# The weight loads of the experts in another order on the Sync queue

### Which function is being tuned?

```python
# exp_w1: (1, 32, 1024, 2048), exp_w2: (1, 32, 1024, 1024)
def _moe(h, router_w, router_b, w1, b1, w2, b2):
    logits = (h @ router_w + router_b).astype(jnp.float32)
    top_val, top_idx = lax.top_k(logits, TOP_K)
    gate = jax.nn.softmax(top_val, axis=-1)
    comb = jnp.sum(jax.nn.one_hot(top_idx, N_EXPERTS, dtype=jnp.float32) * gate[..., None],
                   axis=-2).astype(h.dtype)
    out = jnp.zeros_like(h)
    for e in range(N_EXPERTS):
        gu = h @ w1[e] + b1[e]
        g_lin, up = jnp.split(gu, 2, axis=-1)
        g_lin = jnp.minimum(g_lin, SWIGLU_LIMIT)
        up = jnp.clip(up, -SWIGLU_LIMIT, SWIGLU_LIMIT)
        act = (up + 1.0) * (g_lin * jax.nn.sigmoid(SWIGLU_ALPHA * g_lin))
        out = out + comb[..., e:e + 1] * (act @ w2[e] + b2[e])
    return out

def reference(...):
    ...
        x = x + _moe(h2, router_w[i], router_b[i], exp_w1[i], exp_b1[i], exp_w2[i], exp_b2[i])
        hp = _rmsnorm(x, ple_norm_g[i])
        x = x + jax.nn.sigmoid(hp @ ple_gate_w[i]) * (p[i].astype(x.dtype) @ ple_proj_w[i])
    return _rmsnorm(x, final_g)
```

### What was edited?

For every pair of experts the loop now issues the lower rows of the next even expert ahead of units 5 to 11 of the odd expert before it, and the lower rows of the next odd expert ahead of units 4 to 11 of the even one. The order is thus L(e+1), H(e), D(e), L(e+2), H(e+1), D(e+1), where L are the lower rows, H the upper rows and D the down rows. Up to D(2) the order of the loads is the one of before. The buffers, the waits of each load and the bytes are the same, and the last loads are H(31) and D(31) as before. VectorE computes a second loop count.

```diff
--- before.py
+++ after.py
@@ -106,7 +106,7 @@
         small = sb("small", [P, 8])
         least = sb("least", [P, NT])
         gsum = sb("gsum", [P, NT])
-        pairs = sb("pairs", [P, 1], i32)
+        pairs = sb("pairs", [P, 2], i32)
 
 
         sgT = ring[:, 8:10, :].rearrange("p a (c s) -> p (a c) s", s=S)
@@ -344,64 +344,63 @@
             sp.wait_ge(*done("pe", "logits"))
             load_row(1, 4, odd_unit[4], odd_in[4])
 
-            for u in (0, 2):
-                sp.wait_ge(ring_used[u + 1], 1)
-                load_rows(2, u)
-            sp.wait_ge(ring_used[5], 1)
-            load_row(1, 5, ring[:, 5, :], ring_in[5])
-            sp.wait_ge(ring_used[7], 1)
-            load_rows(1, 6)
-            for u in (8, 10):
-                sp.wait_ge(ring_used[u + 1], 1)
-                load_down(1, u)
-            for u in (0, 2):
-                sp.wait_ge(odd_used[u + 1], 1)
-                load_odd_rows(3, u)
-            sp.wait_ge(odd_used[4], 1)
-            load_row(3, 4, odd_unit[4], odd_in[4])
-            for e in (2, 3):
-                sp.wait_ge(ring_used[5], e)
-                if e == 2:
-                    load_rows(2, 4)
-                else:
-                    load_row(3, 5, ring[:, 5, :], ring_in[5])
-                sp.wait_ge(ring_used[7], e)
+            def low_even(e, turn):
+                for u in (0, 2):
+                    sp.wait_ge(ring_used[u + 1], turn)
+                    load_rows(e, u)
+
+            def low_odd(e, turn):
+                for u in (0, 2):
+                    sp.wait_ge(odd_used[u + 1], turn)
+                    load_odd_rows(e, u)
+                sp.wait_ge(odd_used[4], turn)
+                load_row(e, 4, odd_unit[4], odd_in[4])
+
+            def high_even(e, turn):
+                for u in (4, 6):
+                    sp.wait_ge(ring_used[u + 1], turn)
+                    load_rows(e, u)
+                for u in (8, 10):
+                    sp.wait_ge(ring_used[u + 1], turn)
+                    load_down(e, u)
+
+            def high_odd(e, turn):
+                sp.wait_ge(ring_used[5], turn)
+                load_row(e, 5, ring[:, 5, :], ring_in[5])
+                sp.wait_ge(ring_used[7], turn)
                 load_rows(e, 6)
                 for u in (8, 10):
-                    sp.wait_ge(ring_used[u + 1], e)
+                    sp.wait_ge(ring_used[u + 1], turn)
                     load_down(e, u)
+
+            low_even(2, 1)
+            high_odd(1, 1)
+            low_odd(3, 1)
+            high_even(2, 2)
             sp.wait_ge(*done("dve", "pairs"))
             n_pairs = sp.value_load(pairs[0:1, 0:1], min_val=E // 2, max_val=MAXIT // 2)
+            last_pair = sp.value_load(pairs[0:1, 1:2], min_val=E // 2 - 1, max_val=MAXIT // 2 - 1)
             e_reg = sp.alloc_register("pair_of_experts")
-            with sp.Fori(2, n_pairs) as j:
+            with sp.Fori(1, last_pair) as j:
                 sp.reg_alu(e_reg, j, E // 2 - 1, ALU.bitwise_and)
+                sp.reg_alu(e_reg, e_reg, 1, ALU.logical_shift_left)
+                sp.reg_alu(e_reg, e_reg, 1, ALU.add)
+                e_before = sp.snap(e_reg, min_val=1, max_val=E - 1)
+                sp.reg_alu(e_reg, j, 1, ALU.add)
+                sp.reg_alu(e_reg, e_reg, E // 2 - 1, ALU.bitwise_and)
                 sp.reg_alu(e_reg, e_reg, 1, ALU.logical_shift_left)
                 e_even = sp.snap(e_reg, min_val=0, max_val=E - 2)
                 sp.reg_alu(e_reg, e_reg, 1, ALU.add)
                 e_odd = sp.snap(e_reg, min_val=1, max_val=E - 1)
-                turn, turn_even, turn_odd = sp.snap(j), sp.snap(j * 2), sp.snap(j * 2 + 1)
-
-                for u in (0, 2):
-                    sp.wait_ge(ring_used[u + 1], turn)
-                    load_rows(e_even, u)
-                for u in (4, 6):
-                    sp.wait_ge(ring_used[u + 1], turn_even)
-                    load_rows(e_even, u)
-                for u in (8, 10):
-                    sp.wait_ge(ring_used[u + 1], turn_even)
-                    load_down(e_even, u)
-                for u in (0, 2):
-                    sp.wait_ge(odd_used[u + 1], turn)
-                    load_odd_rows(e_odd, u)
-                sp.wait_ge(odd_used[4], turn)
-                load_row(e_odd, 4, odd_unit[4], odd_in[4])
-                sp.wait_ge(ring_used[5], turn_odd)
-                load_row(e_odd, 5, ring[:, 5, :], ring_in[5])
-                sp.wait_ge(ring_used[7], turn_odd)
-                load_rows(e_odd, 6)
-                for u in (8, 10):
-                    sp.wait_ge(ring_used[u + 1], turn_odd)
-                    load_down(e_odd, u)
+                turn, turn_before, turn_even = sp.snap(j + 1), sp.snap(j * 2 + 1), sp.snap(j * 2 + 2)
+                low_even(e_even, turn)
+                high_odd(e_before, turn_before)
+                low_odd(e_odd, turn)
+                high_even(e_even, turn_even)
+            sp.reg_alu(e_reg, last_pair, E // 2 - 1, ALU.bitwise_and)
+            sp.reg_alu(e_reg, e_reg, 1, ALU.logical_shift_left)
+            sp.reg_alu(e_reg, e_reg, 1, ALU.add)
+            high_odd(sp.snap(e_reg, min_val=1, max_val=E - 1), sp.snap(last_pair * 2 + 1))
             pg_v = ple_gate_w[0].rearrange("(q p c) n -> q p c n", q=2, c=4)
             for i in range(2):
                 for u in range(2 * i, 2 * i + 2):
@@ -890,7 +889,8 @@
             dve.wait_ge(*done("dve", "over"))
             v.tensor_reduce(small[:, 1:2], small[:, 4:4 + S // SLOT - 1], AX.X, ALU.add).then_inc(*tell("dve", "osum"))
             dve.wait_ge(*done("dve", "osum"))
-            v.tensor_scalar(pairs[:, :], small[:, 1:2], float(E // 2), None, ALU.add).then_inc(*tell("dve", "pairs"))
+            v.tensor_scalar(pairs[:, 0:1], small[:, 1:2], float(E // 2), None, ALU.add)
+            v.tensor_scalar(pairs[:, 1:2], small[:, 1:2], float(E // 2 - 1), None, ALU.add).then_inc(*tell("dve", "pairs"))
 
             def expert(turn, last_turn, it, e_next):
 
```

### What does the profiler show before the change?

How to read it: one execution, slowest core, us unless ns; L and a number is a source line. 1 busy time by engine, 2 the same in 40 slices (tenths; PEclk the granted TensorE clock), 3 DMA queues, 4 the chain that set the end, 5 groups by cost and what they waited for, 6 DMA issues and landing times.

```text
span 1172.0 us, 13439 instructions
## 1 busy us (share of the span) xinstructions
PE 1123.3 (96%) x5541; PEld 499.5 (43%) x5541; DVE 267.2 (23%) x545; ACT 176.2 (15%) x283; POOL 50.8 (4%) x56
## 2 busy tenths in 40 slices
PE   9999999999999999999999999999999999999986
PEld 8999845333333333333333333333333333333345
DVE  4745113111111111111111111111111111111154
ACT  4446203000000000000000000000000000000045
POOL 0160020000000000000000000000000000000021
PEclk9999999999999999999999999999999999999989
DMA  8654875898999999999999999999999999999950
GB/s 263 193 172 170 346 266 200 326 430 323 428 428 429 428 428 429 427 426 429 427 429 428 426 428 429 427 428 427 428 428 429 427 429 426 428 428 428 427 238 37
DMA packets 51646, 437.88 MB, mean 374 GB/s; under 512 B 5125, under 2 KB 21001, under 8 KB 24713
## 3 DMA queue, kind: packets, MB, share of 16 engines
q1 hardware_dynamic: 50680, 434.18, 89.4%
q0 software_dynamic: 944, 3.41, 0.8%
HBM read 436.52 MB, written 1.05 MB: 373 GB/s over the span
## 4 chain that ended last, share of the span: by engine, by line
PE 53%; DMA 42%; DVE 2%; ACT 2%; issue 0%; SPq 0%; POOL 0%; DVEq 0%; POOLq 0%; ACTq 0%
DMA ring<-in_exp_w 41%; PE bank L1302 21%; PE bank L1336 8%; PE bank L1031 7%; PE bank L1289 2%; PE bank L1239 2%; PE bank L1268 2%; PE bank L1193 2%; PE bank L1161 1%; PE bank L1150 1%; PE bank L1246 1%; DMA stream<-in_w_out 1%; PE bank L1220 1%; PE bank L1005 1%; ACT work L639 1%; DVE hn L951 1%
## 5 line engine op out<-in xcount | busy, mean ns | idle before, releaser
L1302 PE MATMUL bank<-ring,work 128*64 128x512 f32 x1408 | 311.8, 593 | 21.5 <-DMA ring<-in_exp_w 21.5
L1336 PE MATMUL bank<-ring,work 128*64 128x512 f32 x1024 | 227.7, 597 | 6.3 <-ACT work L639 6.3
L1302 PEld LDWEIGHTS bank<-ring,work 128*64 128x64 f32 x1408 | 99.3, 137 | 228.6 <-issue 184.4
L635 ACT ACTIVATE work<-work 128x512 f32<-128x512 f32 x32 | 20.2, 630 | 765.8 <-DVE work L917 765.8
L1336 PEld LDWEIGHTS bank<-ring,work 128*64 128x64 f32 x1024 | 70.9, 137 | 141.1 <-issue 128.6
L1302 PE MATMUL bank<-stream,work 128*64 128x512 f32 x512 | 112.6, 592 | 0.0
L926 DVE COPY work<-bank 128x512 f32<-128x512 f32 x32 | 22.1, 692 | 302.0 <-PE bank L1336 302.0
L914 DVE COPY work<-ident 128x64 f32 (+1 forms) x32 | 6.2, 195 | 347.9 <-PE bank L1302 347.9
L1031 PE MATMUL bank<-parts 128*128 128x256 f32 x672 | 81.4, 283 | 0.0
L1031 PEld LDWEIGHTS bank<-parts 128*128 128x128 f32 x672 | 80.8, 192 | 0.7 <-issue 0.7
L1302 PEld LDWEIGHTS bank<-stream,work 128*64 128x64 f32 x512 | 36.8, 137 | 73.1 <-issue 73.1
(11 more groups left out here) (203 smaller groups left out, 708.4 us busy)
## 6 DMA issues: line engine op xcount, KB each, us to landing
ring<-in_exp_w SPq DMA_DIRECT2D x144, 2048.0 KB, 22.3
stream<-in_exp_w SPq DMA_DIRECT2D x32, 2048.0 KB, 27.6
work<-in_exp_w SPq DMA_DIRECT2D x16, 1024.0 KB, 33.9
ring<-in_exp_w SPq DMA_DIRECT2D x16, 1024.0 KB, 25.4
stream<-in_w_in SPq DMA_DIRECT2D x15, 1024.0 KB, 8.0
stream<-in_w_out SPq DMA_DIRECT2D x2, 2048.0 KB, 8.5
stream<-in_ple_gate_w SPq DMA_DIRECT2D x2, 2048.0 KB, 23.3
stream<-in_w_branch_pool SPq DMA_DIRECT2D x1, 2048.0 KB, 9.6
```

The costliest lines, as they stand in the source:

```text
L635: a.activation(sigm, lin, ACT.Sigmoid, scale=1.702).then_inc(sig_ready, 1)
L1302: last = mm(ps[q * SLOT:(q + 1) * SLOT, :], xgT[:, k % 4, k // 4, :], rows[:, n * HALF:(n + 1) * HALF], start=False, stop=(k == KD - 1), s ...
L1336: last = mm(y_ps[q * SLOT:(q + 1) * SLOT, :], actT[:, k % 4, k // 4, :], w2u[:, k % 2, q * HALF:(q + 1) * HALF], start=(k == 0), stop=(k = ...
```

### What were the times without the change?

| what | value |
|---|---|
| time, median of 3 runs | 1176.23 us (1174.24 to 1178.58) |
| the profiled execution: its own time | 1173.71 us |
| the profiled execution: span | 1172.0 us |
| TensorE matmul busy (PE) | 1123.3 us, 96% of the span |
| DMA queue q1 | 434.18 MB, 89.4% of 16 engines' span |
| chain that ended last | PE 53%, DMA 42% of the span |
| largest piece of that chain by line | DMA into `ring` from `exp_w`, 41% |
| idle of L1302 (from `ring`) until such a DMA | 21.5 us in all |

### What was predicted before the run?

The prediction took the kernel to be transfer-bound where the change acts. With no bytes removed and the queue full, extra TensorE work after the last landings added 10.9 us and the tail moved along: 1187 us, range 1182.5 to 1192 us.

### What happened to the run time?

The kernel needs nearly the same time, 0.4% more.

| what | before | after |
|---|---|---|
| time, median of 6 runs each | 1175.24 us (1173.31 to 1178.58) | 1180.24 us (1178.60 to 1181.50) |
| the profiled execution: its own time, span | 1173.71 us, 1172.0 us | 1181.50 us, 1179.8 us |
| TensorE matmul busy | 1123.3 us | 1127.3 us |
| chain that ended last | PE 53%, DMA 42% | PE 66%, DMA 28% |
| idle of L1302 until a DMA into `ring` | 21.5 us | 25.0 us |

The ratio after to before is 1.004, with a 95% interval of 1.0024 to 1.0056: slower by 5.0 us in the medians.

What follows compares the result with a forecast made beforehand.

Steps and rivals of the forecast that it cites:

- What bounds the kernel: From 500 us on: transfers bound the kernel, 29.4 us per expert at 427 to 428 GB/s, against TensorE's 28.05 us.
- The term at the end: Last pair: upper rows of expert 30 land at 1094.8 us, then 15.8 us and a 28.05 us turn remain; +10.9 us.
- The step that failed: Load queue: buffers free some 10 us early, so it stays full and the last expert byte lands unchanged, about 1121.7 us.
- the sum: End of the experts: 1138.6 us against 1127.7 before, +10.9 us in all.
- The tail: Last stage: gate rounding waits for the last down matmul, so earlier gate weights give nothing back and it moves along.
- loads are issued too late all through: Expert loads: the 25.57 us from issue to landing are late issue; without 21.5 us of waits, about 1155 us.
- a stall of the queue behind a wait in the new order: Load queue: a stall behind a wait would make the kernel slower than the +10.9 us; no size given.

Runs made afterwards that it cites:

- one early load: Only the lower rows of expert 4 moved ahead of the upper rows of expert 3, against the kernel before; 1174.41 us, measured once, against 1174.62 us.

### Why was the prediction wrong?

**The measured outcome.** The kernel became slower by 5.0 us (1180.24 against 1175.24 us, ratio 1.0024 to 1.0056) because the changed order does two things of opposite sign. With the changed order in the last pair alone the kernel took 1185.64 us against 1174.62 (+11.0 us); with the changed order up to expert 19 and the order of before behind it, 1167.41 us against 1174.62 (-7.2 us). The sum of the two is +3.8 us; the whole change measured +5.0 us, with an interval of +2.8 to +6.6 us, or +4.4 us from the start of expert 0 to the end of the last expert in the profiled pair. The main cause of the slowdown is the order in the last pair: the lower rows of expert 31 are loaded ahead of the upper rows of expert 30, so that a whole turn more is left when TensorE's last wait for a load ends. The main cause of its being smaller than forecast is early: the lower rows of expert 4 now fill a stretch at 270 to 290 us in which the DMA engines had been dry.

**The direction was right, the size was not.** The forecast was +10.9 us, to 1187 us. Slower by over 0.5% had been given a chance of 0.85; the median is slower by 0.4%, and a time within 0.5% had been given 0.11.

**What bounds the kernel, right.** It said that from 500 us on the transfers bound the kernel, 29.4 us an expert against 28.05 us of TensorE. After the change the same windows show 428 GB/s and a DMA share of 1.01.

**The term at the end, right.** It said that the lower rows of expert 31 push the upper and down rows of expert 30 back by 5 MiB, that the last of those upper rows land 26.9 us ahead of the last expert byte, and that from there 15.8 us and a whole turn of 28.05 us are left; before, 15.8 us were left from a landing 9.8 us ahead of that byte. The difference is +10.9 us. The last pair alone cost +11.0 us (ratio 1.0096, 1.0067 to 1.0126). In the trace after the change TensorE's last wait ends 43.9 us before the end of the experts (1091.6 to 1135.5 us), which is 15.8 + 28.05.

**The step that failed.** The prediction said that the buffers of the new order's loads are free some 10 us before their turn to be moved, "so the queue stays full and the last expert byte lands when it did". The first half holds in the main: from 250 us on every expert load of the new order was issued before the one ahead of it had landed, by over 6 us up to 300 us and by 4.6 us in the closest case, at the very end (issued at 1104.2, the one ahead landed at 1108.8). The second half also needs the queue of the old order to have been full from the first load that differs, and it was not. At 270 to 290 us Sync stood in front of units 5, 6 and 7 and then the down units of expert 3 (1 MiB of its weights each), whose buffers expert 2 still used, and the DMA engines fell to 290 and 256 GB/s. The changed order has the lower rows of expert 4 to issue there. Over 250 to 300 us the rate rose from 367 to 428 GB/s, 7.1 us of transfers, and what came behind landed earlier by about that much. The upper rows of expert 30 were forecast to land at 1094.8 us and landed at 1091.6 us; with the 3.4 us taken off by which expert 0 started late in that profile, that is 6.6 us early. With the last pair alone changed, where the dry stretch stays, they landed at 1095.0 us, as forecast. The missing term was -7.1 us, and it would have given 1180 us. It could have been read before: the page of before shows 323 GB/s in the tenth slice, 264 to 293 us, and 428 only from the eleventh on. The windows that carried the sum began at 500 us, behind the place where the first load changes its place.

**The tail, right.** It said that earlier gate weights give nothing back, since their rounding waits for the last down projection. After the change the rounding starts at the end of that projection again (1135.52 us), and from there to the end of the span it is 44.3 us, as before (1127.70 to 1172.0).

**The other ways that were named.** One was that loads are issued too late all through, so that the new order would remove 21.5 us of waits and give 1155 us. Setting it aside was right: the waits were not removed (25.0 us), and the rate from 500 us on did not move. But late issue there was, in one stretch of 20 us, and the new order removed it. The other was a stall of the queue behind a wait in the new order, which would make it slower than the sum. Such a stall was there, but in the old order, and the prediction did not look for it on that side.

### What carries over to other kernels?

When loads are bound by bandwidth and all are needed, as here, their order matters at two ends: whether the DMA engines run dry early on while a wait holds the queue, and how much work is left when the last bytes land. Where the queue stands behind a buffer in use, load ahead what has its buffer free, and at the end load in order of use; the kernel that did both was the fastest here, 7.2 us below the kernel before (ratio 0.9932, 0.9908 to 0.9955). To forecast a reordering, look at the transfer rate at the first load that changes its place and at the last one, not at the steady stretch between them.

### What did the runs show of the hardware?

The granted TensorE clock shifts the start of the experts by nearly as much as the effect that was measured. TensorE's code ahead of them is the same, yet the first bias matmuls of expert 0 started at 201.4 us before, 201.5 us with the last pair changed, 203.3 us with the order changed up to expert 19, 203.8 us with one early load and 204.8 us after. The windows of before (window, length, busy us per engine, PEclk, DMA share, GB/s):

```profile
0.00:40.00 40.00, 37.28 (x274) 35.00 (x276) 18.27 (x17) 19.71 (x23) 2.74 (x17) 1.00 0.70 213
...
160.00:200.00 40.00, 39.05 (x133) 20.59 (x134) 12.69 (x48) 6.72 (x14) 0.57 (x1) 0.91 0.72 266
```

and those of after:

```profile
0.00:40.00 40.00, 37.21 (x256) 34.89 (x256) 16.76 (x15) 19.07 (x22) 2.74 (x17) 0.96 0.66 212
...
160.00:200.00 40.00, 37.27 (x120) 20.06 (x122) 12.20 (x47) 5.67 (x11) 0.57 (x1) 0.87 0.77 287
```

The granted clock was 1.00 and 0.91 of full speed in these windows before, and 0.96 and 0.87 after; in between it was 1.00 in both. Two windows of 40 us at a clock lower by 0.04 each make 3.2 us of lost work, an estimate from these rows, and 3.4 us were measured. The timeline shows where most of it fell (start us, us, engine, line, instruction). Of the first two groups of four matmuls of L1220, one ran at 1.96 us before, and both took 3.76 us after; up to these matmuls the two profiles are level (189.33 and 189.51 us), and behind them expert 0 starts 3.4 us apart. Before:

```profile
189.33 3.23 PE L1220 MATMUL bank<-work 128*128 128x512 f32 x4
193.43 1.96 PE L1220 MATMUL bank<-work 128*128 128x512 f32 x4
```

and after:

```profile
189.51 3.76 PE L1220 MATMUL bank<-work 128*128 128x512 f32 x4
195.06 3.76 PE L1220 MATMUL bank<-work 128*128 128x512 f32 x4
```

From 189 to 194 and from 194 to 199 us the granted clock was 0.71 and 1.00 before, and 0.50, the lower of its two levels (1.2 GHz), and 0.53 after. Each kernel has one profile, so whether the kernel or chance sets this stays open; but the kernel before also varied by itself, from a span of 1171.7 us at a mean granted clock of 0.992 to 1177.0 us at 0.987 in eight runs. Differences of a few microseconds between single profiles are therefore better taken from the start of expert 0 than from the start of the span.
